# Attention's value product as three products of rounded parts, two steps behind the scores

## The edit

The values and the probabilities are each split into a high part, rounded to the matmul's fp32r type, and the fp32r remainder. ScalarE makes the high parts by a copy, GpSimd the low parts by a subtraction. TensorE makes three fp32r products (high by high, low values by high, high values by low probabilities) instead of one fp32 product, and does so two steps behind the scores. The accumulated output is copied out one step later than before, and the values are loaded in four parts through a buffer of a quarter of their size.

```diff
-        V = sb("v", [P, NT, AKV, AD + 1])
+        VR = sb("v", [P, 4, AKV, AD])
+        VH, VL = sb("v_hi", [P, NT, AKV, AD + 1], F32R), sb("v_lo", [P, NT, AKV, AD], F32R)
+        PH, PL = sb("probT_hi", [P, 3, 512], F32R), sb("probT_lo", [P, 3, 512], F32R)
...
+            def probabilities_low(f):
+                pool.wait_ge(ph_ok, f + 1)
+                if f >= 3:
+                    pool.wait_ge(pv_ok, f - 2)
+                g.tensor_tensor(PL[:, f % 3, :], PT[:, f % 3, :], PH[:, f % 3, :].bitcast(F32), ALU.subtract).then_inc(pl_ok, 1)
...
                 for j in range(n + 1):
+                    probabilities_low(FIRST[s] + j)
                     side(FIRST[s] + j)
                 if s + AHEAD < len(STEPS):
                     diagonal(s + AHEAD)
...
-                pe.wait_ge(p_ok, at_st[s, j] + 1)
+                f = FIRST[s] + j
...
+                pe.wait_ge(ph_ok, f + 1)
                 if j == 0 and s:
                     pe.wait_ge(ou_ok, s)
-                nc.tensor.matmul(O[0:AD + 1, :, :], V[:, j, v, :], PT[:, (FIRST[s] + j) % 3, :], start=(j == 0), stop=(j == n)).then_inc(pv_ok, 1)
+                nc.tensor.matmul(O[0:AD + 1, :, :], VH[:, j, v, :], PH[:, f % 3, :], start=(j == 0), stop=False)
+                nc.tensor.matmul(O[0:AD, :, :], VL[:, j, v, :], PH[:, f % 3, :], start=False, stop=False)
+                pe.wait_ge(pl_ok, f + 1)
+                nc.tensor.matmul(O[0:AD + 1, :, :], VH[:, j, v, :], PL[:, f % 3, :], start=False, stop=(j == n)).then_inc(pv_ok, 1)
...
-                    if before:
-                        values(*before)
-                    before = (s, j)
+                    if len(before) == 2:
+                        values(*before.pop(0))
+                    before.append((s, j))
...
+            def probabilities_high(s, j):
+                f = FIRST[s] + j
+                act.wait_ge(p_ok, at_st[s, j] + 1)
+                if f >= 3:
+                    act.wait_ge(pv_ok, f - 2)
+                a.copy(PH[:, f % 3, :], PT[:, f % 3, :]).then_inc(ph_ok, 1)
...
                     if f >= 3:
-                        act.wait_ge(pv_ok, f - 2)
+                        act.wait_ge(pl_ok, f - 2)
                     a.activation(PT[:, f % 3, :], ST[:, u % 2, :], ACT.Exp).then_inc(p_ok, 1)
                     if j == 0 and s + 1 < len(STEPS):
                         shift_row(s + 1)
-                    if j == 0 and s:
-                        out(s - 1)
+                    probabilities_high(s, j)
+                    if ended(f, 1) is not None:
+                        out(ended(f, 1))
```

More of the change, by code:

```diff
@@ L1857, in unit_at @@
         return UNITS_AT.index(f - off) if f - off in UNITS_AT else None
+    V_AT = (3, 28, 60)
+    SPLIT_AT = (8, 40, 80)
     def sums(d, g):
@@ L1908, in attend_and_recur @@
         y_st = [sem(f"y_stored{b}") for b in range(3)]
-        mk_set, l_ok, mx_ok, nm_ok, d_ok, st_ok, p_ok, pv_ok, ou_ok = (sem(n) for n in (
-            "mask_set", "l_ok", "mx_ok", "nm_ok", "d_ok", "st_ok", "p_ok", "pv_ok", "out_ok"))
+        mk_set, l_ok, mx_ok, nm_ok, d_ok, st_ok, p_ok, ph_ok, pl_ok, pv_ok, ou_ok, vh_ok, vl_ok = (sem(n) for n in (
+            "mask_set", "l_ok", "mx_ok", "nm_ok", "d_ok", "st_ok", "p_ok", "p_hi_ok", "p_lo_ok", "pv_ok", "out_ok", "v_hi_ok", "v_lo_ok"))
         g_w, g_ex, g_tr, g_ev, g_dma, own_s = (sem("g_" + n) for n in ("w", "ex", "tr", "ev", "dma", "own"))
@@ L1973, in load_keys, with load_values @@
                 sp.dma_start(K2[0:AD, :, part].bitcast(F32), keys[0]).then_inc(k_in[q], 16)
-                sp.dma_start(V[:, 4 * q:4 * q + 4, :, 0:AD], pg.d["v"][:, 4 * q:4 * q + 4]).then_inc(v_in[q], 16)
+            def load_values(q):
+                if q:
+                    sp.wait_ge(vl_ok, q)
+                sp.dma_start(VR[:, :, :, :], pg.d["v"][:, 4 * q:4 * q + 4]).then_inc(v_in[q], 16)
             load_keys(0)
+            load_values(0)
             load(1)
@@ L1987, in side @@
                     load_keys(2 + f // 60)
+                if f in V_AT:
+                    load_values(V_AT.index(f) + 1)
                 if f == 4:
@@ L2079, in _ @@
             own(g.memset(K2[AD:AD + 1, :, 0:512].bitcast(F32), 1.0))
-            g.memset(V[:, :, :, AD:AD + 1], 1.0).then_inc(row_ok, 1)
+            g.memset(VH[:, :, :, AD:AD + 1].bitcast(F32), 1.0).then_inc(row_ok, 1)
             def diagonal(s):
@@ L2088, in diagonal, with values_low @@
                 last.then_inc(d_ok, 1)
+            def values_low(q):
+                pool.wait_ge(vh_ok, q + 1)
+                g.tensor_tensor(VL[:, 4 * q:4 * q + 4, :, :], VR[:, :, :, :], VH[:, 4 * q:4 * q + 4, :, 0:AD].bitcast(F32), ALU.subtract).then_inc(vl_ok, 1)
+            def probabilities_low(f):
[3 more added lines that the diff above has]
+                g.tensor_tensor(PL[:, f % 3, :], PT[:, f % 3, :], PH[:, f % 3, :].bitcast(F32), ALU.subtract).then_inc(pl_ok, 1)
             def side(f):
+                if f in SPLIT_AT:
+                    values_low(SPLIT_AT.index(f) + 1)
                 k = chunk_at(f, -4)
@@ L2113, in _ @@
                 diagonal(s)
+            values_low(0)
+            pool.wait_ge(vl_ok, 1)
             pool.wait_ge(d_ok, AHEAD)
@@ L2168, in logits_t @@
                 pe.wait_ge(p_ok, u - 1)
[L2169 to L2172, removed]
+                if n == j == 4 and v == 0:
+                    pe.wait_ge(row_ok, 2)
                 o = ST[:, u % 2, :]
@@ L2181, in values @@
                 n, v = STEPS[s]
-                pe.wait_ge(p_ok, at_st[s, j] + 1)
+                f = FIRST[s] + j
+                if n == j and j % 4 == 0 and v == 0:
+                    pe.wait_ge(vl_ok, j // 4 + 1)
+                pe.wait_ge(ph_ok, f + 1)
                 if j == 0 and s:
                     pe.wait_ge(ou_ok, s)
-                nc.tensor.matmul(O[0:AD + 1, :, :], V[:, j, v, :], PT[:, (FIRST[s] + j) % 3, :], start=(j == 0), stop=(j == n)).then_inc(pv_ok, 1)
+                nc.tensor.matmul(O[0:AD + 1, :, :], VH[:, j, v, :], PH[:, f % 3, :], start=(j == 0), stop=False)
+                nc.tensor.matmul(O[0:AD, :, :], VL[:, j, v, :], PH[:, f % 3, :], start=False, stop=False)
+                pe.wait_ge(pl_ok, f + 1)
+                nc.tensor.matmul(O[0:AD + 1, :, :], VH[:, j, v, :], PL[:, f % 3, :], start=False, stop=(j == n)).then_inc(pv_ok, 1)
             def side(f):
@@ L2247, in _ @@
             shift_row(0)
-            before = None
+            before = []
             for s, (n, v) in enumerate(STEPS):
@@ L2261, in _ @@
                     side(FIRST[s] + j)
-            values(*before)
+            for at in before:
+                values(*at)
             for f in range(FLAT, FLAT + 20):
@@ L2328, in _, with values_high @@
             act.dma_start(Q2[0:AD, 0, :, :].bitcast(F32), queries(0)[1]).then_inc(q_in[0], 16)
+            def values_high(q):
+                act.wait_ge(v_in[q], 16)
+                a.copy(VH[:, 4 * q:4 * q + 4, :, 0:AD], VR[:, :, :, :]).then_inc(vh_ok, 1)
+            def probabilities_high(s, j):
[4 more added lines that the diff above has]
+                a.copy(PH[:, f % 3, :], PT[:, f % 3, :]).then_inc(ph_ok, 1)
             def out(s):
@@ L2335, in _ @@
             shift_row(0)
+            values_high(0)
             for s, (n, v) in enumerate(STEPS):
@@ L2344, in _ @@
                         shift_row(s + 1)
-                    if j == 0 and s:
-                        out(s - 1)
+                    probabilities_high(s, j)
+                    if ended(f, 1) is not None:
+                        out(ended(f, 1))
+                    if f in SPLIT_AT:
+                        values_high(SPLIT_AT.index(f) + 1)
                     side(f)
```

## What the kernel has to compute

```python
def block(args):
    ...
    logits = jnp.einsum('bqgrd,bqkgd->bqgrk', q_b, k_sel).astype(jnp.float32) * att_scale
    logits = jnp.where(valid[:, :, None, None, :], logits, NEG_INF)
    p = jax.nn.softmax(logits, axis=-1)
    return jnp.einsum('bqgrk,bqkgd->bqgrd', p.astype(v.dtype), v_sel)
```

## Where the time went without the edit

| what | value |
|---|---|
| median of 3 runs | 3365.78 us (3364.29 to 3367.91) |
| span of the profiled execution | 3365.9 us |
| attention and recurrence stage | about 1195 to 1893 us of the span |
| TensorE busy, whole span | 3001.8 us (89%) |
| VectorE, ScalarE, GpSimd busy | 2484.1, 1814.6, 462.3 us |
| value product, idle before it | 20.1 us, of which 17.7 for the exponential |
| exponential of the scores, idle before it | 276.8 us, nearly all for the scores |

### Its profile

How to read it: one execution, slowest core, us unless ns; L and a number is a source line. 1 busy time by engine, 2 the same in 40 slices (tenths; PEclk the granted TensorE clock), 3 DMA queues, 4 the chain that set the end, 5 groups by cost and what they waited for, 6 DMA issues and landing times. The chain is left out here.

```text
span 3365.9 us, 44849 instructions
## 1 busy us (share of the span) xinstructions
PE 3001.8 (89%) x13008; PEld 2234.4 (66%) x13008; DVE 2484.1 (74%) x3912; ACT 1814.6 (54%) x2527; POOL 462.3 (14%) x603
## 2 busy tenths in 40 slices
PE   7998899899899967999989789998499999999990
PEld 5766778678678633555545467887388888888870
DVE  6577589899999965676663445542899999999985
ACT  5322467587678443443434333332477777777770
POOL 0211110100000042221111000000111111111115
PEclk9999999999999978999999899999699999999995
DMA  3222533233212275545423466552478879667868
GB/s 125 88 69 75 146 104 125 92 119 96 65 60 76 67 166 136 116 100 109 92 67 66 125 198 175 170 175 94 188 287 316 319 287 349 243 251 256 310 246 340
DMA packets 382434, 545.93 MB, mean 162 GB/s; under 512 B 36624, under 2 KB 217536, under 8 KB 382160
## 3 DMA queue, kind: packets, MB, share of 16 engines
q1 hardware_dynamic: 349952, 434.02, 41.7%
q0 software_dynamic: 28448, 100.94, 7.9%
q10 hardware_dynamic: 3888, 9.18, 0.7%
HBM read 510.70 MB, written 138.19 MB: 193 GB/s over the span
## 5 line engine op out<-in xcount | busy, mean ns | idle before, releaser
L915 DVE TENSOR_TENSOR e_w_lo<-e_raw,e_w_hi 128x1024 fp32r<-128x1024 f32 x386 | 446.5, 1217 | 2.8 <-ACT e_w_hi L772 2.8
L1585 PE MATMUL x_ps<-h_hi,w_hi 128*128 128x512 f32 (+1 forms) x992 | 391.2, 394 | 5.6 <-PEq L90 4.5
L1585 PE MATMUL x_ps<-h_lo,w_hi 128*128 128x512 f32 (+1 forms) x992 | 389.1, 392 | 0.0
L1585 PE MATMUL x_ps<-h_hi,w_lo 128*128 128x512 f32 (+1 forms) x992 | 389.1, 392 | 0.0
L772 ACT CAST e_w_hi<-e_raw 128x1024 fp32r<-128x1024 f32 x386 | 377.2, 1054 | 4.9 <-PE e_pG L710 4.9
L2370 DVE CUSTOM_DVE_ANT_0 t_junk<-t_L,t_mask 128x512 bf16<-128x512 f32 (+3 forms) x320 | 185.8, 607 | 182.3 <-PE t_L L2146 181.4
L1772 DVE TENSOR_SCALAR_CACHE_REDUCE x_relu<-x_score,x_cand 128x1024 uint8<-128x1024 f32 (+3 forms) x217 | 315.6, 1486 | 3.6
L1687 ACT ACTIVATE x_relu<-x_score,x_cand 128x896 int8<-128x896 f32 (+3 forms) x217 | 281.0, 1296 | 59.8 <-DVE x_cand L1779 59.6
L2185 PE MATMUL t_O<-t_probT,t_v 128*65 128x512 f32 x544 | 292.2, 619 | 20.1 <-ACT t_probT L2342 17.7
L2342 ACT ACTIVATE t_probT<-t_ST 128x512 f32<-128x512 f32 x272 | 160.3, 593 | 276.8 <-PE t_ST L2177 276.2
L710 PE MATMUL e_pG<-e_w_hi,e_x_hi 128*128 128x512 f32 x768 | 246.7, 403 | 3.6 <-DVE e_x_lo L910 3.6
(11 more groups left out here) (417 smaller groups left out, 6285.8 us busy)
## 6 DMA issues: line engine op xcount, KB each, us to landing
e_raw<-in_w_exp_gate SPq DMA_DIRECT2D x392, 256.0 KB
e_raw<-in_w_exp_up SPq DMA_DIRECT2D x392, 256.0 KB
e_raw<-in_w_exp_down SPq DMA_DIRECT2D x192, 512.0 KB
projT<-x_out SPq DMA_DIRECT2D x120, 256.0 KB, 3.1
slot_out<-e_y POOLq DMA_DIRECT2D x48, 512.0 KB, 6.2
w_raw<-in_w_in SPq DMA_DIRECT2D x40, 512.0 KB
o_gate<-projT SPq DMA_DIRECT2D x32, 512.0 KB
slot_out<-x_zeros SPq DMA_DIRECT2D x31, 512.0 KB
```

Of the source, the lines that this page charges most:

```text
L915: nc.vector.tensor_tensor(w_lo[:, u, :], raw[:, u, :], w_hi[:, u, :].bitcast(F32), ALU.subtract).then_inc(gl, 1)
L1585: last = nc.tensor.matmul(ps[0:w, u % 4, :], wt[:, m % 2, kk, 0:w], ht[:, kk, q * 512:(q + 1) * 512], start=(kk == 0 and s == 0), stop=(kk ...
```

## Timing with the edit

New time over old: 1.0263, so slower.

The changed kernel took 3457.34 us (median of 4 runs, 3454.1 to 3460.73) against 3366.85 us before: a ratio of 1.0263, 95% interval 1.0248 to 1.0279. It is 90.5 us slower, and the forecast was 3325 us. (The kernel before has a fourth run here, which moves its median from 3365.78 to 3366.85 us.)

A forecast was written before the change was run, and what follows sets the result against it. The prediction took TensorE's stream to set the pace in the attention stage and summed 3366 - 46 (rounded products) - 15 (second step of distance) + 18 (burst waits) = 3323 us. It predicted 3325 us, range 3298 to 3366.

The forecast's parts named there:

- TensorE's stream sets the pace: Attention stage: TensorE, busy 622.93 of 698 us, sets the pace; the rest of the kernel stays as it is.
- Three rounded products at 0.23 us each in place of one at 0.86: Value product in each attention step: three rounded products cost 0.69 us instead of 0.86, saving 0.17 us a step.
- 46 us for that: Attention stage: 0.17 us saved on each of 272 steps, 46 us, all on the path.
- 15 us for the second step of distance: Value product's wait for the exponential, 11.2 us in 200, should mostly go: about 15 us in the stage.
- ScalarE's copy as load that stays under the average: Attention stage: one more 128x512 copy a step, 0.58 us, 158 us in all, takes ScalarE to 443 of 698 us.
- I put 18 us on such waits: Bursts: four diagonals of 0.69 us ahead of a step's subtraction cost 18 us, mostly in early, short rows of tiles.
- GpSimd's 272 subtractions, 373 us: Attention stage: 272 subtractions at 1.37 us, 373 us, take GpSimd to about 525 us, under TensorE on average.
- The rival, GpSimd as the pacer: Attention stage: GpSimd keeps part of its maxima wait, subtractions queued behind, ending near 3395 us; slower was given 0.13.

## Review

### Why the prediction was wrong

The main cause of the measured 90 us: GpSimd's new subtraction reads two tensors from SBUF for about 1.3 us in each of 272 steps, and most of VectorE's instructions with two SBUF inputs that begin meanwhile stand while it does: a 128x4 product of 0.16 us took 1.18 us. VectorE's busy time in the stage rose from 425 to 522 us for the same instructions. With the subtraction replaced by memsets of the same length and the same waits, VectorE fell to 429 us and the kernel from 3457.3 to 3384.7 us, so 73 of the 90 us hang on the reading. An idle subtraction put into the kernel before, whose result nobody uses, slowed it by 85 us.

Point by point:

- "TensorE's stream sets the pace" held only loosely. TensorE was busy 623 of 698 us, but three engines' in-order queues cross in every step, and 75 us were already waits. Averages (VectorE 425, GpSimd 150 of 698) show neither that nor what one engine's instruction does to another's. A single place of the trace before did: at 1682.87 us three convolution steps took 3.38 us instead of 2.3, with one GpSimd product of two SBUF tensors beside them.
- Three rounded products at 0.23 us each in place of one at 0.86: right. They start 0.23 us apart in the changed kernel.
- 46 us for that and 15 us for the second step of distance, "all on the path": mis-sized. With neither subtraction nor copy the kernel took 3349.7 us against 3369.6, so the two together brought 20 us, not 61. The value product's own wait did fall, from 20.1 to 3.5 us. Of the rest, 27 us stand in two waits: the score products' idle time rose from 24.6 to 36.8 us and that of the 512-wide plain logits from 13.6 to 28.1 us. The granted clock of the stage was 0.92 instead of 0.94; its share wasn't measured.
- ScalarE's copy as load that stays under the average: it stayed under, 450 of 783 us, and cost 17 us where no subtraction ran (3367.1 against 3349.7 us). The forecast gave it no cost of its own.
- "I put 18 us on such waits" for the bursts of GpSimd: the size fits GpSimd's time and place alone, 18 us with memsets in the subtraction's place (3384.7 against 3367.1) and about 15 us when the third product didn't wait (3457.3 against 3441.9). Its near equality is partly luck: "most of it in the early, short rows" isn't what the memset run shows, where the third product waited 24.5 us for the low part and only 6.7 of them before 1300 us, and that the four diagonals ahead of a subtraction make these waits wasn't tested.
- The step that failed: GpSimd's 272 subtractions, 373 us, were counted as a load of GpSimd that stays under TensorE's on average. What they take from VectorE was put at nothing, without a reason. It is the 73 us: VectorE's busy time is 522 us with the subtraction and 429 with memsets of the same length.
- The rival, GpSimd as the pacer because it keeps its wait for the maxima with the subtractions queued behind it, about 3395 us, had the right side and the wrong reason: from 1500 to 1700 us that wait fell from 92.3 to 4.5 us, and GpSimd stood 65 us waiting for ScalarE's copies.

Taken one after another, the runs give -20 us for the products and the distance, +17 for the copy, +18 for GpSimd's time and place and +73 for its reading. That these make 88 us is no test, since each is the difference of two neighbouring times from 3369.6 to 3457.3 us; the 90.5 is taken against 3366.85 us. In another order the shares would differ: without the copy, the kernel with a shorter subtraction took 54 us less than the change.

VectorE's delays reach TensorE by two roads: ScalarE's waits for VectorE rose by 62 us in all (tanh 60.0 to 91.9, gate exponential 54.1 to 84.1), with the next attention exponential behind them in order, and TensorE's waits for the row maxima rose from 17.3 to 57.0 us. With memsets in the subtraction's place these waits are 45.8, 48.4 and 23.3 us. Without any subtraction they are 42.1, 55.9 and 36.7, so about half of the rise at the maxima isn't the subtraction's. How the 73 us divide between the two roads wasn't separated. TensorE's clock has a part in it too: the granted clock of the stage fell from 0.94 to 0.88. After TensorE had stood 2.33 us, a third product at 1616.85 us took 0.69 us instead of 0.39, and the granted clock of the 2.9 us from there was 0.50, the lower level of 1.2 GHz. The stage had 0.91 with the memsets and 0.92 with both subtraction and copy left out, so about half of the fall went with the reading; what the clock cost by itself wasn't measured.

### What to carry to other kernels

Before work goes to an idle GpSimd, look at what VectorE runs at that time: each of its instructions with two SBUF inputs can stand for the length of a GpSimd instruction that reads two. Price it by VectorE's queue and by those that wait for it, not by GpSimd's idle share. Look in the trace for such GpSimd instructions that are there already, and at what VectorE's took beside them. A quick test is an idle copy of the planned instruction in the kernel as it is; here it cost 85 us, where the whole change cost 90. And a stream that is busy 89% of a stage isn't a bound by which savings can be summed: of 61 us forecast to come off TensorE's path, 20 arrived.

### What the runs showed of the hardware

- A VectorE tensor_tensor of 128x4, 0.16 us alone, took 1.18 us on average when it began just after GpSimd's two-input subtraction (7 of 7 between 1.15 and 1.22), and ended with it. Beside memsets it took 0.16 to 0.17 in 27 of 27. Starts inside GpSimd's 128x128 tensor_scalar (the diagonals) took 0.16 to 0.19 in 9 of 9, though that instruction reads SBUF as well; two others of VectorE's 128x4 products took 0.30 and 0.32 there.
- The hold goes both ways: in the three cases where VectorE's 128x512 product with two SBUF inputs (t_m_T) and a subtraction began within 0.01 us of each other, VectorE's took its usual 0.69 us and the subtraction 1.82 instead of 1.28.
- A reciprocal with one SBUF input took 0.17 us in 7 of 7 starts inside a subtraction.
- VectorE's tensor_scalar with one SBUF input is held too: 0.17 alone, 1.22 inside a subtraction (5 of 5). Beside memsets another tensor_scalar of 128x4 (L2523 in that run) took 0.38 us on average in 10 of 10 starts, against 0.17 alone; its mean of 407 ns has in it one of 1.40 that began beside GpSimd's subtraction for the values. The page "SBUF — State Buffer" of the Trainium skill, section "Who interferes with whom", says that tensor_scalar can run in a 2-port mode, and that VectorE contends with GpSimd in such a mode. The rows beside the memsets agree.
- A 128x512 subtraction on GpSimd took 1.33 us on average with two tensors and 1.08 with one tensor read twice.
